# Where small attention jobs stand in a stream of weight matmuls, and half of a mask

## The edit

Four things, all in the first block. In jobs 1 and 2 of `slc` and `win` (the mask with index 0, whose first 128 columns are zero) the mask is no longer put into the bank first, 512 columns for each half; the first score product starts the bank, and the mask is added last, on the 256 columns that hold keys 128 to 255. The transposition of the compressed keys stands behind unit 1 of `yr1` instead of ahead of it. The scores of `win` job 0 stand ahead of the turns of `slc` job 2, and the turns of `win` job 0 one weight unit later. The transposition of the compressed probabilities (`pc`) comes ahead of `win` job 0's values, with the plan of the `turn` banks changed to match, and these two, like the compressed output, stand a unit later, so that the latter is directly ahead of the next scores.

```diff
-              ("gates", 4), ("slc2t", 2), ("slc2v", 1), ("win0t", 2), ("win0v", 1), ("pc", 1), ("cmp", TT), ("yr", 4),
+              ("gates", 4), ("slc2t", 2), ("slc2v", 1), ("win0t", 2), ("pc", 1), ("win0v", 1), ("cmp", TT), ("yr", 4),
...
-                for i in range(2):
+                half_masked = m > 0 and mask == 0
+                for i in range(2) if not half_masked else ():
                     pe.matmul(pair[:, i, :], ident_r[:, :],
                               masks[:, mask, S - w:S].unsqueeze(1).to_broadcast([P, per, w]), start=True, stop=False)
...
-                                       keys[half, kbase + g, 0:w], start=False, stop=k == per - 1)
+                                       keys[half, kbase + g, 0:w], start=half_masked and k == 0,
+                                       stop=not half_masked and k == per - 1)
+                for i in range(2) if half_masked else ():
+                    mm = pe.matmul(pair[:, i, :].rearrange("p (n k) -> p n k", k=w)[:, :, P:], ident_r[:, :],
+                                   masks[:, mask, P:S].unsqueeze(1).to_broadcast([P, per, P]), start=False, stop=True)
...
             scores_of("slc", 1)
+            fill("yr1", [1])
             pe.wait_ge(s_kcd, 1)
             turned("kc", 0, [kcd[:, :, :].rearrange("p i d -> p (i d)")])
-            fill("yr1", [1])
             values_of("slc", 0, 0)
             turn_read(pe, "kc", 0)
...
+            scores_of("win", 0)
             turns_of("slc", 2, 0)
-            scores_of("win", 0)
             fill("gm0", [2])
             values_of("slc", 2, 0)
             fill("gm0", [3])
+            fill("gm1", [0])
             turns_of("win", 0, 1)
-            fill("gm1", [0])
-            values_of("win", 0, 1)
+            fill("gm1", [1])
             pe.wait_ge(s_pcw, 1)
             turned("pc", 0, [pc[:, t, :, :].rearrange("p h n -> p (h n)") for t in range(TT)])
-            fill("gm1", [1])
+            values_of("win", 0, 1)
+            fill("gm1", [2])
             turn_read(pe, "pc", 0)
             turn_read(pe, "vb", 0)
...
-            fill("gm1", [2])
             scores_of("win", 1)
```

## What the kernel has to compute

```python
q = rope_partial(rmsnorm(q, q_norm_w), t)
kc = rope_partial(rmsnorm(compress_mlp(...), k_norm_w[0]), cmp_end)
p_c = softmax(where(mask_c, q @ kc.T * scale, NEG))          # compressed
o_cmp = p_c @ vc
p = softmax(where(tok <= t, q @ k_s.T * scale, NEG))          # slc
o_slc = p @ v_s
p_w = softmax(where(mask_w, q @ k_w.T * scale, NEG))          # win
o_win = p_w @ v_w
o = g[0] * o_cmp + g[1] * o_slc + g[2] * o_win
merged = gate[..., :D] * (o @ w_nsa_up) + gate[..., D:] * (o_lru @ w_lru_up)
```

## The kernel as it stood

| | before |
|---|---|
| median of 3 | 1428.17 us |
| profiled execution | 1427.98 us |
| its span | 1426.2 us |
| TensorE matmul busy | 1410.8 us (99%) |
| VectorE busy | 883.8 us (62%) |
| ScalarE busy | 794.4 us (56%) |
| granted TensorE clock | 0.999 |
| mean share of DMA engines in each fortieth of the span | 30% to 90% for most |
| chain that ended last | TensorE 95%, ScalarE 2%, VectorE 2% |
| stretch 92 to 100 us | TensorE 7.14 of 8.00 us |
| stretch 119 to 131 us | TensorE 11.47 of 12.00 us |
| stretches 100 to 119, 131 to 144, 144 to 186 us | TensorE 19.00, 13.00, 42.00 us (all) |

### One profiled run, no edit

One profiled execution on the slowest core, in us unless ns is written; L12 is line 12 of the kernel. 1 busy time (PEld: TensorE's weight loads), 2 busy tenths in 40 slices (PEclk: granted clock), 3 DMA queues, 4 the chain that ended last, 5 costly groups with the idle time before them and its releaser, 6 DMA issues.

```text
span 1426.2 us, 20392 instructions
## 1 busy us (share of the span) xinstructions
PE 1410.8 (99%) x7616; PEld 1158.2 (81%) x7616; DVE 883.8 (62%) x1205; ACT 794.4 (56%) x1231; POOL 17.2 (1%) x28
## 2 busy tenths in 40 slices
PE   8999999999999999999999999999999999999997
PEld 7777788888888888888788888888888887888886
DVE  5868766665655556566865565655564668655555
ACT  7678656554355444476754444554544767644434
POOL 1100000000000000000000000000000000000000
PEclk9999999999999999999999999999999999999999
DMA  9833455655566655543466566566655434766550
GB/s 307 307 98 103 153 196 167 202 181 176 186 192 202 182 189 182 159 156 112 125 209 188 181 201 189 169 196 187 186 183 162 148 102 122 218 180 188 188 199 30
DMA packets 129577, 249.57 MB, mean 175 GB/s; under 512 B 8488, under 2 KB 11904, under 8 KB 129504
## 3 DMA queue, kind: packets, MB, share of 16 engines
q1 hardware_dynamic: 126912, 240.52, 53.6%
q0 software_dynamic: 2240, 7.73, 1.6%
q10 hardware_dynamic: 352, 0.32, 0.1%
HBM read 247.49 MB, written 1.05 MB: 174 GB/s over the span
## 4 chain that ended last, share of the span: by engine, by line
PE 95%; ACT 2%; DVE 2%; issue 0%; DMA 0%; SPq 0%; ACTq 0%
PE acc L2199 28%; PE acc L2201 28%; PE acc L2200 28%; PE turn L2212 5%; PE pair L2633 2%; PE pair L2240 1%; PE turn L2264 1%; ACT w_hi L696 1%; DVE w_lo L1318 1%; PE turn L2329 0%; ACT sm L786 0%; PE turn L2353 0%; DMA stage<-in_w_in 0%; PE pair L2234 0%; DVE taps L1860 0%
## 5 line engine op out<-in xcount | busy, mean ns | idle before, releaser
L1318 DVE TENSOR_TENSOR w_lo<-stage,w_hi 128x1024 fp32r<-128x1024 f32 (+2 forms) x464 | 552.0, 1200 | 364.4 <-ACT w_hi L696 359.0
L696 ACT ACTIVATE w_hi<-stage 128x1024 fp32r<-128x1024 f32 (+2 forms) x464 | 478.1, 1042 | 450.9 <-PE acc L2201 448.9
L2199 PE MATMUL acc<-w_hi,x_hi 128*128 128x512 f32 (+2 forms) x1280 | 506.3, 396 | 1.5 <-DVE x_lo L1374 1.2
L2201 PE MATMUL acc<-w_hi,x_lo 128*128 128x512 f32 (+2 forms) x1280 | 494.4, 386 | 0.0
L2200 PE MATMUL acc<-w_lo,x_hi 128*128 128x512 f32 (+2 forms) x1280 | 494.3, 386 | 0.0
L2199 PEld LDWEIGHTS acc<-w_hi,x_hi 128*128 128x128 f32 x1280 | 240.5, 188 | 53.1 <-issue 5.2
L2201 PEld LDWEIGHTS acc<-w_hi,x_lo 128*128 128x128 f32 x1280 | 240.4, 188 | 50.1
L2200 PEld LDWEIGHTS acc<-w_lo,x_hi 128*128 128x128 f32 x1280 | 240.9, 188 | 44.9
L2199 PE MATMUL acc<-w_hi,g_hi 128*128 128x512 f32 x352 | 137.7, 391 | 0.0
L2200 PE MATMUL acc<-w_lo,g_hi 128*128 128x512 f32 x352 | 137.1, 389 | 0.0
L2201 PE MATMUL acc<-w_hi,g_lo 128*128 128x512 f32 x352 | 137.0, 389 | 0.0
(11 more groups left out here) (344 smaller groups left out, 1129.1 us busy)
## 6 DMA issues: line engine op xcount, KB each, us to landing
stage<-in_ffn_w_gate_up SPq DMA_DIRECT2D x176, 512.0 KB, 3.7
stage<-in_ffn_w_down SPq DMA_DIRECT2D x88, 512.0 KB, 4.5
stage<-in_w_in SPq DMA_DIRECT2D x64, 512.0 KB, 4.4
stage<-in_w_ff SPq DMA_DIRECT2D x64, 512.0 KB, 4.3
stage<-in_w_out SPq DMA_DIRECT2D x16, 512.0 KB, 3.9
stage<-in_w_ple_gate SPq DMA_DIRECT2D x16, 512.0 KB, 4.5
stage<-in_w_lru_up SPq DMA_DIRECT2D x8, 512.0 KB, 3.9
stage<-in_w_o SPq DMA_DIRECT2D x8, 512.0 KB, 4.6
```

The source lines that it names most:

```text
L696: act.activation(w_hi[:, n.slot(SPLIT), 0:t, 0:w], stage[:, n.slot(STAGE), 0:t, 0:w], ACT.Copy).then_inc(hi_done, 1)
L1318: dve.tensor_tensor(w_lo[:, n.slot(SPLIT), 0:t, 0:w], stage[:, n.slot(STAGE), 0:t, 0:w], w_hi[:, n.slot(SPLIT), 0:t, 0:w].bitcast(F32), AL ...
L2199: pe.matmul(dst, xh, wh, start=kt == 0, stop=False)
L2201: mm = pe.matmul(dst, xl, wh, start=False, stop=kt == last)
```

## Forecast, written ahead of the run

The prediction took TensorE to bound the kernel and summed 1.25 us from waits, 0.9 us from masks and 0.2 us from one interruption less to 2.3 us, giving 1425.9 us, range 1424.9 to 1427.6 us.

## On the chip

New time over old: 0.9975, so close to no change.

The kernel takes 1424.52 us (median of 10, 1423.37 to 1424.91) against 1428.18 us (median of 10) for the kernel before: 3.7 us less, ratio 0.9975 with a 95% interval of 0.9967 to 0.9982, that is 2.6 to 4.7 us. The profiled execution took 1424.91 us with a span of 1423.1 us, 3.1 us shorter than the span before, at a granted clock of 0.998.

A forecast was written before the change was run, and what follows sets the result against it.

The forecast's parts named there:

- What a place is worth that TensorE no longer waits at: Three waits in the first block, at compressed keys, gate's bank and fourth job's turns, vanish at recorded idle: together 1.25 us.
- The 0.2 us on the gate's bank goes because scores stand there first: Before the third job's turns, TensorE's 0.2 us wait for the gates' bank disappears, as the fourth job's scores come first.
- The further unit covers the microsecond by which ScalarE's copy of the third job comes later: Ahead of the fourth job's turns, one more weight unit removes a 0.2 us wait and hides the copy's 1 us delay.
- No new wait for the compressed keys: VectorE's copy out of the bank starts at 97.49 us; value products, about 1.0 us, end near 98.3 us and cover it.
- The masks, 0.12 us each, 0.9 us: In four jobs with two masks each, halving the 512 columns saves 0.12 us per mask, 0.9 us in all.
- One interruption of the weight stream less, 0.2 us: Compressed output and next scores stand together, so score products break the weight matmuls once less, saving 0.2 us.
- The way to the slower side: Keys' copy, or ScalarE's and VectorE's work around third and fourth job, comes late: about 1431.5 us; slower by over 0.2%: 0.04.

## Review

### Why the prediction was wrong

The prediction gave 1425.9 us with a range of 1424.9 to 1427.6 us, a gain of 2.3 us; measured were 1424.52 us, 0.4 us below the range, and a gain of 3.7 us (2.6 to 4.7). The main cause of the gain is that TensorE, which bounds the kernel, no longer stands still at three places of the first block. With the new places of the jobs and units alone, and the masks as before, the kernel took 1425.73 us against 1428.01 us. TensorE then needed 2.20 us less from the first job's turns to the last job's values (called the stretch below; jobs are counted in program order, `slc` 0 to 2 and then `win` 0 to 2). For the whole change the stretch is 3.17 us shorter, 80.53 in place of 83.70 us.

*What a place is worth that TensorE no longer waits at.* This step failed. The prediction took the three waits at their recorded idle time, 0.9 + 0.2 + 0.2 = 1.25 us: for the compressed keys, for ScalarE's `lru_r` to leave the gates' bank, and for the weights (`sm`) of the fourth job. From start to start they cost 0.92, 0.76 and 0.40 us, 2.1 us together. The records of matmuls overlap when nothing waits: one of a weight unit is recorded with 0.39 us and the next starts after 0.23 us; the group of gates is recorded with 1.89 us and the next group starts after 1.54 us. The list of waits counts from the recorded end, so each wait costs this overlap more than it says. The Trainium skill, "TensorE: Matmul & The Clock Gate", section "Step-by-step: what each phase is for", says that the drain of one matmul overlaps the fill of the next when they come back to back. The trace agrees, with 0.23 us between starts of matmuls that are recorded with 0.39 us.

*"The 0.2 us on the gate's bank goes because scores stand there first."* The direction was right, the size off by most: 0.76 us. Of it 0.50 us is the wait itself, recorded as 0.16 us: the next group started 2.04 us behind the gates' start in place of 1.54 us. A further 0.34 us was a second wait inside the next group, the third job's turns. Four of its eight transposes needed the second bank, which ScalarE left 0.86 us after the first (119.73 and 120.59 us); the fourth transpose's record ended at 120.50 us and the fifth started at 120.64 us. Since the eight transposes stand as one group, that wait is in no list; it shows as 1.19 us to the next start in place of 0.85 us. The 0.50 and 0.34 us are more than 0.76 us mainly because masks behind the gates hold TensorE 0.11 us longer than behind the transposes.

*The further unit covers the microsecond by which ScalarE's copy of the third job comes later.* Right, and necessary. With only the fourth job's scores moved ahead of the third job's turns, and no further unit, the fourth job's turns waited 1.48 us instead of 0.23 us, and from the start of the last gates to them it was 12.70 us instead of 12.22 us. The lateness was less than assumed: the copy started 4.07 us behind the gates' start in place of 3.60 us, half a microsecond.

*No new wait for the compressed keys.* Right: VectorE took them out at 97.59 us (97.49 before) and the value products covered the copy with 0.3 us to spare.

*The masks, 0.12 us each, 0.9 us.* Right: with the masks halved and last the stretch is 0.97 us shorter than with the new places alone. With the masks changed alone it is 0.83 us shorter, and the kernel took 1427.11 us against 1428.01 us: there the job ahead of the compressed keys gives nothing, since TensorE reaches the keys earlier and waits until the same time. It is the columns, not the place behind the scores: from the second job's turns to its values it was 5.50 us with the masks first at full width, 5.46 us with them last at full width, and 5.19 us with them last at half width.

*One interruption of the weight stream less, 0.2 us.* Wrong by most of it. The compressed output and the next scores now stand together. From the fourth job's turns to the first turn of `yr` it was 16.84 us; with the new places alone it is 14.05 us with one unit (2.72 us) less, so they save 0.07 us. In place of the interruption the group behind the compressed output takes longer: the fifth job's masks hold TensorE 0.75 us up to the scores there, and 0.55 us behind a unit.

*The way to the slower side*, copies that come too late for the new order, did not happen, since no wait is left in the stretch.

The sum of what was seen in the trace is 3.17 us, and the span is 3.1 us shorter; the medians differ by 3.7 us. With 3.17 us the time would have been 1425.0 us, just inside the range. The remaining 0.5 us, which put it below, lies within the interval and has no cause that the runs show. Part of the scatter between executions may have a place, though only the profiled executions show it: a wait of 1.0 to 1.4 us without a releaser in the second block, ahead of the convolution's products. It was in those of the kernel before, of the one after and of four others, but not in that with the masks alone, whose span was 1.9 us shorter than before though its stretch gained only 0.8 us.

### What to carry to other kernels

Where an engine with overlapping records is the bound, cost a wait by the time from start to start against the same pair of groups without it, not by the idle time in the list; here that turns 1.25 us into 2.1 us. Look inside merged groups too: a group that holds its successor longer than its twins elsewhere hides a wait, here 0.34 us. When a job's turns are moved back to avoid a wait, follow the engines behind them to where their result is next asked for, and put cover there, or the gain comes back as a longer wait (here 0.76 us won and 1.24 us given back without the further unit).

### What the runs showed of the hardware

A wait on TensorE cost 0.07 us more than its recorded idle behind the score products (the group is recorded with 1.13 us, and without a wait the next start comes after 1.06 us), 0.16 us more behind a weight unit's matmul of 512 columns, and 0.35 us more behind the gates. The 0.16 us behind a unit held for a wait of 1.48 us as for one of 0.23 us; for the gates there is one place. The change from score products, with two records for each matmul of the program, to products with one (masks, weights) cost about 0.2 us on whichever came next: 0.46 in place of 0.23 us on the unit's first matmul, or 0.66 in place of 0.47 us for two full masks behind the scores.
